# Moving the new tokens' small steps and two forget-gate steps behind the first key transposes

**Trace summary.** The page is one execution under the profiler, slowest core; times in us unless marked ns, Lnnn a source line. Parts: engine busy times, 40 slices in busy tenths (PEclk is TensorE's granted clock), DMA queues, the critical chain, the costliest instruction groups (busy, mean ns, idle before and its releaser), DMA issues.

```text
span 1391.9 us, 22841 instructions
## 1 busy us (share of the span) xinstructions
PE 1204.0 (87%) x9564; PEld 739.9 (53%) x9564; DVE 505.8 (36%) x830; ACT 272.5 (20%) x442; POOL 159.8 (11%) x227
## 2 busy tenths in 40 slices
PE   7999999778899789989959999699888888877882
PEld 4788555456777567777747755343333333332330
DVE  2012466865565865644622343421100110110003
ACT  2122345411221422322310011101000000000000
POOL 4000000122211321111100000101100011001000
PEclk9999999966999789999979999799989999998887
DMA  7114100265877999999999340699999999999985
GB/s 250 61 61 153 53 9 22 105 205 174 267 263 296 361 344 380 365 378 333 377 317 361 125 194 31 229 427 424 426 427 427 427 426 426 424 428 425 428 352 201
DMA packets 103636, 396.08 MB, mean 285 GB/s; under 512 B 14258, under 2 KB 34882, under 8 KB 83056
## 3 DMA queue, kind: packets, MB, share of 16 engines
q1 hardware_dynamic: 84288, 313.42, 57.3%
q0 software_dynamic: 15200, 78.29, 14.9%
q10 hardware_dynamic: 4048, 2.93, 0.6%
HBM read 386.19 MB, written 16.27 MB: 289 GB/s over the span
## 4 chain that ended last, share of the span: by engine, by line
PE 69%; DMA 12%; DVE 9%; issue 6%; ACT 2%; SPq 1%; DVEq 0%; POOLq 0%; ACTq 0%
PE ps L1288 15%; PE ps L1311 6%; PE ps L760 6%; PE ps L763 6%; DMA arena<-in_w_gate_exp 5%; DVE arena L1970 5%; PE ps L1113 4%; DMA arena<-in_cache_v 4%; PE ps L1175 4%; PE ps L1096 4%; PE ps L910 3%; PE ps L944 2%; PE ps L1084 2%; PE ps L831 1%; PE ps L1274 1%
## 5 line engine op out<-in xcount | busy, mean ns | idle before, releaser
L1288 PE MATMUL ps<-arena 128*64 128x512 f32 x512 | 255.5, 658 | 67.4 <-issue 65.9
L1289 PE MATMUL ps<-arena 128*64 128x512 f32 x512 | 256.0, 658 | 0.0
L1288 PEld LDWEIGHTS ps<-arena 128*64 128x64 f32 x512 | 74.7, 152 | 214.5 <-issue 212.2
L1970 DVE STREAM_TRANSPOSE arena<-arena 128x1024 f32<-128x1024 f32 x128 | 149.8, 1216 | 0.1
L617 POOL DMA_INDIRECT arena<-in_cache_k,arena x64 | 67.1, 1048 | 572.6 <-DVE arena L1970 316.1
L1096 PE MATMUL ps<-mixers,arena 128*128 128x272 f32 x512 | 131.1, 404 | 0.0
L910 PE MATMUL ps<-arena 128*32 128x128 f32 x2048 | 83.1, 308 | 37.1 <-DVE arena L1970 25.2
L1096 PEld LDWEIGHTS ps<-mixers,arena 128*128 128x128 f32 x512 | 94.5, 192 | 23.7 <-issue 6.9
L910 PEld LDWEIGHTS ps<-arena 128*32 128x32 f32 x2048 | 64.9, 123 | 47.1 <-DVE arena L1970 34.7
L2217 DVE TENSOR_TENSOR arena<-ps,router_w 128x1024 f32<-128x1024 f32 x16 | 19.6, 1225 | 192.8 <-PE ps L1274 192.7
L763 PE MATMUL ps<-arena,mixers 128*128 128x512 f32 x192 | 87.4, 606 | 1.5 <-DMA arena<-in_w_in 1.5
(11 more groups left out here) (358 smaller groups left out, 1426.2 us busy)
## 6 DMA issues: line engine op xcount, KB each, us to landing
arena<-in_cache_v SPq DMA_DIRECT2D x256, 256.0 KB, 7.3
arena<-in_w_gate_exp SPq DMA_DIRECT2D x32, 2048.0 KB, 32.3
arena<-in_w_up_exp SPq DMA_DIRECT2D x32, 2048.0 KB, 36.8
arena<-in_w_down_exp SPq DMA_DIRECT2D x22, 2048.0 KB, 37.5
mixers<-in_w_down_exp SPq DMA_DIRECT2D x10, 2048.0 KB, 37.3
arena<-in_w_in SPq DMA_DIRECT2D x6, 2048.0 KB
arena<-in_w_in SPq DMA_DIRECT2D x16, 512.0 KB
arena<-expert_outs SPq DMA_DIRECT2D x4, 1024.0 KB, 8.1
```

Source lines behind the costliest of these rows:

```text
L1288: mm(ps[0:BLK, 1 + u, :], own, wgv[w][:, k, :], start=k == 0, stop=k == KD - 1)
L1289: last = mm(ps[BLK:P, 1 + u, :], own, wuv[w][:, k, :], start=k == 0, stop=k == KD - 1)
L1970: v.transpose(out, keys_of(n)[:, 2 * half:2 * half + 2, :].rearrange("p j (b k) -> p j b k", k=32)).then_inc(S("keys_turned"), 1)
```

**Old kernel.**

| what | before |
|---|---|
| median of 3 runs | 1397.66 us (1393.55 to 1403.56) |
| the profiled execution's own time | 1393.66 us |
| its span in the profile | 1391.9 us |
| PE (TensorE matmul) busy | 1204.0 us, 87% of the span |
| DVE (VectorE) busy | 505.8 us, 36% |
| ACT (ScalarE) busy | 272.5 us, 20% |
| DMA, mean over the span | 285 GB/s |

**Task.**

```python
def stick_breaking_weights(z, mask):
    log_keep = jnp.where(mask, jax.nn.log_sigmoid(-z), 0.0)
    remain = lax.cumsum(log_keep, axis=z.ndim - 1, reverse=True)
    return jnp.exp(jnp.where(mask, z + remain, -jnp.inf))

def sb_decode(q, k_new, v_new, k_past, v_past, bias):
    z_past = jnp.einsum('bqhd,bkhd->bhqk', q, k_past)
    z_new = jnp.einsum('bqhd,bkhd->bhqk', q, k_new)
    z = jnp.concatenate([z_past, z_new], axis=-1) * scale + bias[None, :, None, None]
    a = stick_breaking_weights(z, mask)
    return (jnp.einsum('bhqk,bkhd->bqhd', a[..., :P], v_past)
            + jnp.einsum('bhqk,bkhd->bqhd', a[..., P:], v_new))

# HGRN2, per token: f = lb + (1 - lb) * sigmoid(f_hg)
#   S_t = diag(f_t) S_{t-1} + (1 - f_t) i_t^T,   o_t = S_t^T q_t
```

**Patch.** The sequence of the small jobs differs on every engine; no instruction is added or dropped. Two waits change what they name: SyncE's first value loads wait for the second batch of new products and not the first, and ScalarE's first read of the scores waits for the third batch of new products and not for the copy that VectorE makes of it. On VectorE, `forget(3)`, `forget(4)` and `attn_pair_out` go from ahead of the loop into it, `new_losses` goes from n = 0 to n = 2, `new_remains` from ahead of the turn of unit 2 to behind the turn of unit 3, and `new_base` from n = 3 to n = 4. On TensorE `new_sums` goes from n = 1 to n = 2 and `new_values` from the end of n = 3 to the start of n = 4. All HGRN2 phases come one unit later.

```diff
-HG0 = 4
+HG0 = 5
...
                 if n == 3:
-                    sp.wait_ge(S("new_products"), 1)
+                    sp.wait_ge(S("new_products"), 2)
                     g_load(0)
                     value_loads(0)
                     value_loads(1)
...
                 if n == 0:
                     attn_values(CT - 1)
+                if n == 4:
+                    new_values()
...
-                if n == 1:
+                if n == 2:
                     new_sums()
-                if n == 3:
-                    new_values()
...
                 if m:
                     act.wait_ge(S("set_weights"), m)
                 else:
-                    act.wait_ge(S("new_rows"), 4)
+                    act.wait_ge(S("new_products"), 3)
...
-                if n == 2:
+                if n == 3:
                     new_weights()
-                if n == 3:
                     log_f(0)
...
             keys_turned(1)
-            forget(3)
-            forget(4)
-            attn_pair_out(CT - 1)
             for n in range(UNITS):
                 m, s = divmod(n, PER_SET)
-                if n == 2:
-                    new_remains()
                 if m and s == 3:
                     remains(m - 1)
                 if n >= 2:
                     keys_turned(n)
...
-                if n == 0:
+                if n == 2:
                     new_losses()
-                if n == 2:
+                    attn_pair_out(CT - 1)
                     keys_of_f(0)
                 if n == 3:
+                    new_remains()
+                if n == 4:
                     new_base()
+                if n in (4, 5):
+                    forget(n - 1)
```

**Effect.** Change in run time: -1.3%.

The changed kernel takes 1377.84 us (median of 4 runs, 1374.30 to 1387.19) against 1398.34 us before (median of 4 runs); the ratio is 0.9872 with a 95% interval of 0.9837 to 0.9907. In a second set of runs it was 0.9846 (0.9790 to 0.9903). That is 18 and 21.5 us; 6 us were forecast. The spans of the two profiled executions are 1391.9 and 1372.6 us.

The account below looks back on a forecast made before the run. The prediction took VectorE to set the pace where the change acts. Of 7.6 us gained by unit 4 it kept about 6, so 1397.7 - 6 = 1391.7 us, with a range of 1383 to 1401 us.

Parts of the forecast that it names:

- The first units: Start of the unit loop: unit 2 turned at about 273.3 us, unit 4 scored at 286.2 instead of 293.8, 7.6 us gained.
- HGRN2 phases come one unit later, so in time they stand about where they stood: Unit loop: HGRN2 phases keep about their times while units run ahead of them; no gain of its own was given.
- A head start is passed on: From 500 to 560 us, TensorE busy for 59.20 of 60 us: this full stretch starts earlier by what was gained.
- a possible loss to transfers: From 470 to 500 us units may already wait for transfers, losing part of the gain; about 6 of 7.6 us kept.
- The way to the other side: Up to 470 us HGRN2 phases set the pace; one slot later, 6 to 7 us are lost: 1404 us.

Follow-up runs that it names:

- VectorE's swap: Changed kernel with HG0 = 4 and, on VectorE, a set's losses ahead of the same unit's HGRN2 phase: 1377.00 us, ratio 0.9897 to the kernel before.

**Why the prediction was wrong.**

The forecast was 1391.7 us, with a range down to 1383; the changed kernel takes 1377.84 us. The direction was right, and the size was a third of what was measured.

**The main cause of the outcome.** The change shortens the first part of the unit loop in two ways, and I had counted one. `HG0` is the unit of the loop at which the phases of the HGRN2 recurrence begin. (1) The turn of key unit 2 no longer waits behind small jobs on VectorE: with the new order of the small jobs alone, HG0 left at 4, the kernel is 9.1 us faster (ratio 0.9935, 0.9903 to 0.9966); SyncE's later loads have a share in this. (2) HG0 = 5 takes the HGRN2 steps out of the way of the steps that carry a set of scores forward. On VectorE the decay products waited 43.2 us for ScalarE between 296 and 470 us, and the losses and the next key turn stood behind them in the program; after, it is 16.6 us. Moving only the losses ahead of that wait, on top of the new order and with HG0 = 4, brings the wait to 8.1 us and the kernel to a gain of 14.3 us (ratio 0.9897, 0.9857 to 0.9938), where the whole change has 18 and 21.5 us in two sets. In the traces most of what this second way gives is clock and not waiting: between the scores of units 4 and 12 that move of the losses took 2.6 us of idle time from TensorE, and the same 796 matmuls took 7.9 us less, at a mean granted clock of 0.88 in place of 0.77.

**The first units: right.** I had unit 4 scored 7.6 us earlier, by turning unit 2 at about 273 us in place of 282. The traces show 7.0 us (22.7 us behind unit 0 before, 15.7 after).

**"HGRN2 phases come one unit later, so in time they stand about where they stood": the step that failed.** I treated HG0 as a shift of the recurrence with no value of its own. The phases have a period of four units and so have the sets of scores; the shift changes which of a set's steps each HGRN2 phase meets, on all engines, for four tiles. The second tile's decay sums start 53.1 us behind unit 0 in place of 61.7: the recurrence came forward too. The term that I put at nothing is 12 us in the traces between units 4 and 12 (7.0 us ahead at the one, 19.1 at the other): 3.0 us of idle time of TensorE, by estimate 1.7 us of recurrence work that only comes later, and the rest TensorE's higher clock. In the kernel's time, HG0 = 5 as the only edit gave 4.5 us, and on top of the new order it gave 9 to 12 us. The collision could have been read beforehand, though not its price: VectorE's longest wait in that stretch was 12.43 us, ahead of the decay product, with the losses right behind.

**SyncE's later loads: a second term put at nothing.** I gave the later start of the gate weight and value loads no term. With these loads early again and all else changed, the gain is 13.2 us (ratio 0.9905, 0.9871 to 0.9940), 5 to 8 us less than the whole change, and unit 3's turn waits 2.79 us for its keys in place of 0.53. The sign is clear in the trace; the size is uncertain, as the interval overlaps that of the whole change.

**A head start is passed on: right for most of it.** I kept 6 of 7.6 us for a possible loss to transfers. Of 19.1 us at unit 12, 16.4 were left at the first branch product. The loss came before unit 26 (15.9 us ahead), where the postponed recurrence phase is made up, and not from 470 us on, where I had looked for it: from 500 to 700 us TensorE's waits for values rose from 5.3 to 13.3 us, and the lead did not shrink. Behind the branch products nothing changes (660.7 and 660.5 us to the end).

**The way to the other side did not come.** I had feared that the HGRN2 phases set the pace and that one slot later would cost 6 to 7 us. With HG0 = 5 as the only edit the kernel is 4.5 us faster (ratio 0.9968, 0.9935 to 1.0000), so at least not slower.

**What stays open.** The ratios of the new order alone and of HG0 = 5 alone multiply to 0.9903, and the whole change has 0.9872 and 0.9846; whether the excess is real is at the edge of the intervals. Within the new order, VectorE's steps and ScalarE's new first wait were not run apart. How the worth of HG0 = 5 splits between VectorE and ScalarE isn't settled either: putting ScalarE's steps later by hand cost 6.0 us, since it delayed the next tile's log, and no run took ScalarE's collision away without that.

**What to carry to other kernels.**

When two pipelines of the same period share engines with fixed programs, moving one by a slot is no small step: it decides for every period which step waits behind which. Before pricing such a shift, list for each engine what stands behind its longest wait in one period, and see whether it still stands there after the shift; a wait costs what is queued behind it. A swap on one engine can be tried first, but ask what else the moved step releases.

**What the runs showed of the hardware.**

The granted clock was the larger part of the price between units 4 and 12: there the same 796 matmuls took 62.95 us of TensorE at a mean clock of 0.77, and 55.01 us at 0.88 once VectorE's losses stood ahead of its wait. Windows before (the clock is the third number from the end):

```profile
304.00:312.00 8.00, 6.12 (x83) 5.23 (x82) 7.09 (x12) 0.01 (x1) 2.34 (x3) 0.68 0.18 31
312.00:320.00 8.00, 7.93 (x97) 6.94 (x100) 4.04 (x6) 0.62 (x1) 2.34 (x3) 0.50 0.65 249
...
300.00:350.00 50.00, 43.59 (x503) 35.02 (x503) 30.51 (x50) 7.76 (x15) 11.71 (x15) 0.73 0.52 168
```

After:

```profile
304.00:312.00 8.00, 8.00 (x76) 6.17 (x68) 3.43 (x5) 0.00 (x0) 3.79 (x6) 0.78 0.67 213
312.00:320.00 8.00, 6.58 (x136) 5.59 (x136) 5.79 (x11) 3.39 (x6) 0.46 (x1) 1.00 0.52 153
...
300.00:350.00 50.00, 47.98 (x769) 39.42 (x765) 37.77 (x59) 13.04 (x23) 15.32 (x19) 0.93 0.71 238
```

Before, TensorE idled for 1.9 of the 8 us from 304, and in the next 8 us it looks busier than after (7.93 against 6.58 us) while issuing fewer matmuls (97 against 136), at 0.50 of the clock, the lower level of 1.2 GHz. Over 50 us the mean clock is 0.73 before and 0.93 after; with the new order and HG0 = 4 it is 0.73, and 0.90 with VectorE's swap on top. The same 32 score matmuls take 1.94 us at the lower level and 1.08 us at the full one, so idle time of some microseconds is paid for again in the work behind it. The Trainium skill says in "TensorE: Matmul & The Clock Gate", in the section on what is actually happening, that the gate follows how busy the engine has lately been; the windows agree, in that the clock came back where the gaps went. No run changed the clock alone; its share is read from busy times of the same matmuls.

I had also not expected the scatter of single executions: ten runs of one kernel lay between 1374 and 1390 us, as wide as the effects in question, so a single trace shows where a gain arises and the repeated runs how large it is.
